# Choosing the experts of twelve of sixteen token tiles inside the merge's tail, and making the token table and the first gather ahead of the weights' table

## What was changed

The choice of group and experts becomes a class that works on any run of tiles and writes what is chosen over the logits. It is called twice: for twelve tiles in the merge's tail, on VectorE between the reading of the third and of the fourth batch of logits, and for the last four tiles at the head of the route stage. The single table becomes two: token numbers first (32 products with 64 columns in fp32r), then the weights (32 products in plain fp32, so the weights are no longer split in two). The list of rows is made from the token table, and GpSimd starts the first gather inside the route stage; the expert stage no longer does. There the first rows are split after 3 of the expert's weight slices instead of after 6.

```diff
+class Choice:
+    def __init__(self, lg, work, desc):
+        n = lg.shape[1]
+        fields, at = {}, 0
+        for name, w in (("gm", 1), ("gk", NG), ("km", 1), ("gsel", NG), ("el", EPG), ("ek", EPG), ("el2", EPG), ("wide", NE)):
+            fields[name] = work[:, at * n:(at + w) * n].rearrange("p (t n) -> p t n", n=w)
+            at += w
+        self.n, self.lg, self.desc, self.fields = n, lg, desc, fields
+    def best(self, nc, link, vals, best, key, sel, n):
+        km = self.fields["km"]
+        link(nc.vector.tensor_reduce(best, vals, axis=AX.X, op=ALU.max))
+        link(nc.vector.tensor_tensor(key, vals, best.to_broadcast([P, self.n, n]), ALU.is_equal))
+        link(nc.vector.tensor_tensor(key, key, self.desc[:, 0:n].unsqueeze(1).to_broadcast([P, self.n, n]), ALU.mult))
+        link(nc.vector.tensor_reduce(km, key, axis=AX.X, op=ALU.max))
+        link(nc.vector.tensor_tensor(sel, key, km.to_broadcast([P, self.n, n]), ALU.is_equal))
+    def choose(self, nc, link):
+        lg, gm, gk, gsel, el, ek, el2, wide = self.lg, *(self.fields[k] for k in ("gm", "gk", "gsel", "el", "ek", "el2", "wide"))
+        self.best(nc, link, lg[:, :, 0:NG], gm, gk, gsel, NG)
+        link(nc.vector.tensor_tensor(wide.rearrange("p t (g e) -> p t g e", g=NG), lg[:, :, NG:].rearrange("p t (g e) -> p t g e", g=NG),
+                                     gsel.unsqueeze(3).to_broadcast([P, self.n, NG, EPG]), ALU.mult))
+        link(nc.vector.tensor_tensor(chosen(lg, "gap"), lg[:, :, 0:NG], gm.to_broadcast([P, self.n, NG]), ALU.subtract))
+        link(nc.vector.tensor_copy(chosen(lg, "group"), gsel))
+        link(nc.vector.tensor_reduce(el, wide.rearrange("p t (g e) -> p t e g", g=NG), axis=AX.X, op=ALU.add))
+        self.best(nc, link, el, chosen(lg, "m1"), ek, chosen(lg, "sel1"), EPG)
+        link(nc.vector.scalar_tensor_tensor(el2, chosen(lg, "sel1"), NEG, el, ALU.mult, ALU.add))
+        self.best(nc, link, el2, chosen(lg, "m2"), ek, chosen(lg, "sel2"), EPG)
+def chosen(lg, what):
+    at, n = {"group": (0, NG), "sel1": (NG, EPG), "sel2": (NG + EPG, EPG), "gap": (NG + 2 * EPG, NG), "m1": (2 * NG + 2 * EPG, 1),
+             "m2": (2 * NG + 2 * EPG + 1, 1)}[what]
+    return lg[:, :, at:at + n]
...
             over_steps(pool, step)
+            for j in range(EPG):
+                nc.gpsimd.memset(desc[:, j:j + 1], float(EPG - j)).then_inc(desc_made, 1)
...
                 for r in range(B * i + 2, min(B * i + 6, NT)):
                     low_row(r)
                 read_logits(i - 1)
+            links = [0]
+            def link(ins):
+                links[0] += 1
+                ins.then_inc(chain, 1)
+                dve.wait_ge(chain, links[0])
+            dve.wait_ge(logits, NBATCH - 1)
+            dve.wait_ge(desc_made, EPG)
+            Choice(lg[:, 0:NT - B, :], pb[:, 0:WORK * (NT - B)], desc).choose(nc, link)
             read_logits(NBATCH - 1)
-def route_phase(nc, lg, bounds, idx, weight, x1_pad, raw, load_raw):
+def route_phase(nc, lg, bounds, idx, weight, x1, raw, load_raw, xg, gathered):
...
+    LATE = BANK // P
     with Phase(nc, "r") as ph:
-        values = ph.sb("values", [P, 2, NT, 3, SLOTS], F32R)
+        tokens, weights = ph.sb("tokens", [P, 2, NT, SLOTS], F32R), ph.sb("weights", [P, 2, NT, SLOTS])
...
+        work, gexp = ph.sb("work", [P, WORK * LATE]), ph.sb("gexp", [P, NT, NG])
+        gsel, sel1, sel2 = (chosen(lg, what) for what in ("group", "sel1", "sel2"))
...
-        table = ph.ps("table", [P, 3 * SLOTS])[:]
+        token_table, weight_table = ph.ps("token_table", [P, SLOTS]), ph.ps("weight_table", [P, SLOTS])
...
-            follow(ptt(pair[:, 1, :].unsqueeze(2), pair[:, 0, :].unsqueeze(2), e2[:], ALU.mult))
-            nc.gpsimd.tensor_copy(pair_hi[:], pair[:]).then_inc(split_pair, 1)
-            pool.wait_ge(split_pair, 1)
-            ptt(pair_lo[:], pair[:], f(pair_hi[:]), ALU.subtract).then_inc(split_pair, 1)
+            ptt(pair[:, 1, :].unsqueeze(2), pair[:, 0, :].unsqueeze(2), e2[:], ALU.mult).then_inc(paired, 1)
+            pool.wait_ge(idx_made, 1)
+            pool.wait_ge(zeroed, 16)
+            pool.indirect_dma_start(out=xg[:], out_offset=None, in_=x1,
+                                    in_offset=bass.IndirectOffsetOnAxis(ap=idx[:, 0:1], axis=0)).then_inc(gathered, 16)
         @block.tensor
         def _(pe):
@@ -2244,12 +2306,17 @@
             nc.tensor.matmul(pp[:].rearrange("p e t -> p (e t)"), ones_r[:], upto[:].rearrange("p e t -> p (e t)"), start=False, stop=True).then_inc(product, 1)
             for q, (c, ts_of) in enumerate(QUARTERS):
-                pe.wait_ge(valued, q + 1)
-                pe.wait_ge(weighed, q + 1)
+                pe.wait_ge(in_row, q + 1)
+                pe.wait_ge(*((tokened, q + 1) if q < 2 else (tokened_late, q - 1)))
                 for t in range(ts_of.start, ts_of.stop):
-                    last = nc.tensor.matmul(table, rows[:, c, t, :], values[:, c, t].rearrange("p v n -> p (v n)"),
-                                            start=(c == 0 and t == 0), stop=(c == 1 and t == NT - 1))
-            last.then_inc(inverted, 1)
+                    last = nc.tensor.matmul(token_table[:], rows[:, c, t, :], tokens[:, c, t, :], start=(c == 0 and t == 0), stop=(c == 1 and t == NT - 1))
+            last.then_inc(listed, 1)
+            for q, (c, ts_of) in enumerate(QUARTERS):
+                pe.wait_ge(*((weighed, q + 1) if q < 2 else (weighed_late, q - 1)))
+                for t in range(ts_of.start, ts_of.stop):
+                    last = nc.tensor.matmul(weight_table[:], f(rows[:, c, t, :]), weights[:, c, t, :], start=(c == 0 and t == 0),
+                                            stop=(c == 1 and t == NT - 1))
+            last.then_inc(summed, 1)
...
             act.wait_ge(exp_in, 1)
-            nc.scalar.activation(gexp[:], gexp[:], ACT.Exp).then_inc(exp_out, 1)
+            nc.scalar.activation(gexp[:], chosen(lg, "gap"), ACT.Exp).then_inc(exp_out, 1)
             act.wait_ge(exp_in, 2)
             nc.scalar.activation(e2[:], e2[:], ACT.Exp).then_inc(exp_out, 1)
-            act.wait_ge(split_pair, 2)
-            for q, (c, ts_of) in enumerate(QUARTERS):
-                act.wait_ge(in_tile, c + 1)
+            act.wait_ge(casts, 3)
+            act.wait_ge(in_tile, 2)
+            for c, ts_of in QUARTERS[2:]:
                 for t in range(ts_of.start, ts_of.stop):
-                    last = nc.scalar.activation(values[:, c, t, 2, :], here[:, c, t, :], ACT.Copy, scale=pair_lo[:, c, t:t + 1])
-                    if (c, ts_of) == QUARTERS[-1]:
-                        last = nc.scalar.activation(values[:, c, t, 0, :], here[:, c, t, :], ACT.Copy, scale=token_f[:, t:t + 1])
+                    last = nc.scalar.activation(tokens[:, c, t, :], here[:, c, t, :], ACT.Copy, scale=token_f[:, t:t + 1])
+                last.then_inc(tokened_late, 1)
+            act.wait_ge(paired, 1)
+            for c, ts_of in QUARTERS[:2]:
+                for t in range(ts_of.start, ts_of.stop):
+                    last = nc.scalar.activation(weights[:, c, t, :], here[:, c, t, :], ACT.Copy, scale=pair[:, c, t:t + 1])
                 last.then_inc(weighed, 1)
...
-            def first_of_best(vals, best, key, sel, n):
-                link(red(best[:], vals, axis=AX.X, op=ALU.max))
-                link(tt(key[:], vals, over(best[:], n), ALU.is_equal))
-                link(tt(key[:], key[:], desc[:, 0:n].unsqueeze(1).to_broadcast([P, NT, n]), ALU.mult))
-                link(red(km[:], key[:], axis=AX.X, op=ALU.max))
-                link(tt(sel[:], key[:], over(km[:], n), ALU.is_equal))
-            first_of_best(lg[:, :, 0:NG], gm, gk, gsel, NG)
-            tt(gexp[:], lg[:, :, 0:NG], over(gm[:], NG), ALU.subtract).then_inc(exp_in, 1)
-            gate4 = gsel[:].unsqueeze(3).to_broadcast([P, NT, NG, EPG])
-            link(tt(wide[:], lg[:, :, NG:].rearrange("p t (g e) -> p t g e", g=NG), gate4, ALU.mult))
-            link(red(el[:], wide[:].rearrange("p t g e -> p t e g"), axis=AX.X, op=ALU.add))
-            first_of_best(el[:], m1, ek, sel1, EPG)
-            link(nc.vector.scalar_tensor_tensor(el2[:], sel1[:], NEG, el[:], ALU.mult, ALU.add))
-            first_of_best(el2[:], m2, ek, sel2, EPG)
-            tt(e2[:], m2[:], m1[:], ALU.subtract).then_inc(exp_in, 1)
-            link(tt(either[:], sel1[:], sel2[:], ALU.add))
+            Choice(lg[:, NT - LATE:, :], work[:], desc[:]).choose(nc, link)
+            dve.sem_inc(exp_in, 1)
+            gate4 = gsel.unsqueeze(3).to_broadcast([P, NT, NG, EPG])
+            tt(e2[:], chosen(lg, "m2"), chosen(lg, "m1"), ALU.subtract).then_inc(exp_in, 1)
+            link(tt(either[:], sel1, sel2, ALU.add))
...
-            for c, ts_of in QUARTERS:
+            for q, (c, ts_of) in enumerate(QUARTERS):
                 n = ts_of.stop - ts_of.start
                 tt(rows[:, c, ts_of], count_f[:].unsqueeze(1).to_broadcast([P, n, P]),
```

(74 more changed lines are left out.)

## The computation

```python
glog = (xt @ w_group + b_group)
pg = jax.nn.softmax(glog, -1)
gsel = jnp.argmax(glog, -1)
pg_sel = jnp.take_along_axis(pg, gsel[:, None], 1)[:, 0]
elog = (xt @ w_router + b_router).reshape(t, N_GROUPS, EXPERTS_PER_GROUP)
elog = jnp.take_along_axis(elog, gsel[:, None, None], 1)[:, 0]
pe = jax.nn.softmax(elog, -1)
topv, topi = lax.top_k(pe, TOP_K)
wts = pg_sel[:, None] * topv / jnp.sum(topv, -1, keepdims=True)
eid = (gsel[:, None] * EXPERTS_PER_GROUP + topi).reshape(-1)
```

## The kernel as it stood

| | |
|---|---|
| Time, median of 3 | 2612.86 us (2610.13 to 2613.41) |
| Profiled execution's own time | 2613.01 us |
| Its span | 2611.3 us |
| PE busy | 2455.9 us, 94% of the span |
| DVE busy | 1705.2 us, 65% |
| ACT busy | 1259.3 us, 48% |
| POOL busy | 438.9 us, 17% |
| Mean granted TensorE clock | 0.972 of full speed |
| Third batch of logits read by DVE | starts 1621.43 us, lasts 0.30 us |
| `r_here`, two DVE operations, one for each choice | start 1646.93 us, last 2.35 us together |
| `r_rows` / `r_values`, DVE, each operation | 1.22 us / 0.68 us |
| Last table value made by DVE | starts 1657.36 us |
| First index picked by POOL in the expert stage | 1661.88 us |
| First expert's products, start to start | 0.43 us until 1677.67 us, 0.23 us after |
| First weight split by ACT in the expert stage | 1661.87 us |

### One profiled run, no edit

The page is one execution under the profiler, slowest core; times in us unless marked ns, Lnnn a source line. Parts: engine busy times, 40 slices in busy tenths (PEclk is TensorE's granted clock), DMA queues, the critical chain, the costliest instruction groups (busy, mean ns, idle before and its releaser), DMA issues. The chain is left out here.

```text
span 2611.3 us, 41852 instructions
## 1 busy us (share of the span) xinstructions
PE 2455.9 (94%) x12559; PEld 2060.8 (79%) x12560; DVE 1705.2 (65%) x3389; ACT 1259.3 (48%) x2177; POOL 438.9 (17%) x536
## 2 busy tenths in 40 slices
PE   7999999889999999999999998599999999999990
PEld 6888888778888888887888886488888888888880
DVE  6666666667776777776544544785775657757856
ACT  5444333444544545445111113485775757757856
POOL 1111111110110101100233331111111111111110
PEclk9999999999999999999999999699999999999995
DMA  6333443576855657545544433687897779768947
GB/s 226 105 105 104 129 130 107 148 202 199 230 168 193 209 186 216 169 143 210 192 145 135 128 138 128 259 303 240 319 337 255 261 243 347 262 225 311 389 145 265
DMA packets 230539, 535.85 MB, mean 205 GB/s; under 512 B 26048, under 2 KB 92864, under 8 KB 228400
## 3 DMA queue, kind: packets, MB, share of 16 engines
q1 hardware_dynamic: 162000, 422.54, 46.7%
q0 software_dynamic: 16416, 56.57, 8.9%
q10 hardware_dynamic: 52032, 55.61, 6.1%
HBM read 415.63 MB, written 119.01 MB: 205 GB/s over the span
## 5 line engine op out<-in xcount | busy, mean ns | idle before, releaser
L2688 DVE TENSOR_TENSOR e_wl<-rw_raw,e_wh 128x1024 fp32r<-128x1024 f32 (+1 forms) x384 | 446.6, 1219 | 25.5 <-ACT e_wh L2601 25.3
L2601 ACT ACTIVATE e_wh<-rw_raw 128x1024 fp32r<-128x1024 f32 (+1 forms) x384 | 377.1, 1049 | 4.0 <-PEq L74 4.0
L1285 PE MATMUL b_pg<-b_g_wh,jb_w_low 128*128 128x512 f32 x1024 | 336.6, 402 | 2.0 <-DVE b_g_out L1498 1.1
L2551 PE MATMUL e_p_gu<-e_wh,e_xh 128*128 128x512 f32 (+1 forms) x784 | 310.6, 396 | 0.8 <-DVE e_xl L2693 0.8
L2553 PE MATMUL e_p_gu<-e_wl,e_xh 128*128 128x512 f32 (+1 forms) x784 | 306.3, 391 | 0.0
L2552 PE MATMUL e_p_gu<-e_wh,e_xl 128*128 128x512 f32 (+1 forms) x784 | 305.7, 390 | 0.0
L1285 PEld LDWEIGHTS b_pg<-b_g_wh,jb_w_low 128*128 128x128 f32 x1024 | 185.3, 190 | 36.6 <-issue 3.9
L1343 ACT ACTIVATE b_th<-b_t 128x512 fp32r<-128x512 f32 (+3 forms) x160 | 85.4, 534 | 264.2 <-PE b_t L1267 256.0
L1285 PE MATMUL b_pg<-b_g_wl,jb_w_low 128*128 128x512 f32 x512 | 204.7, 400 | 0.0
L1438 DVE TENSOR_SCALAR_CACHE_REDUCE b_sc<-b_s 128x512 f32<-128x512 f32 (+4 forms) x320 | 175.8, 580 | 33.3 <-PE b_s L1256 31.1
L402 PE MATMUL j_pg<-qkv_w_hi,j_xh 128*128 128x512 f32 (+1 forms) x512 | 192.1, 375 | 5.0 <-DVE qkv_w_lo L729 5.0
(11 more groups left out here) (410 smaller groups left out, 5476.0 us busy)
## 6 DMA issues: line engine op xcount, KB each, us to landing
rw_raw<-w_gate_up SPq DMA_DIRECT2D x256, 512.0 KB, 7.6
rw_raw<-w_down SPq DMA_DIRECT2D x128, 512.0 KB, 9.3
jb_w_low<-xt_hi SPq DMA_DIRECT2D x64, 512.0 KB, 3.7
jb_w_low<-xt_lo SPq DMA_DIRECT2D x64, 512.0 KB, 5.0
gates<-b_g_out ACTq DMA_DIRECT2D x64, 256.0 KB, 5.6
m_gt<-gates SPq DMA_DIRECT2D x16, 1024.0 KB, 9.2
jb_lead<-qk_hi SPq DMA_DIRECT2D x36, 256.0 KB, 6.7
jb_lead<-qk_lo SPq DMA_DIRECT2D x36, 256.0 KB, 7.5
```

What stands on the lines that cost most here:

```text
L1285: last = nc.tensor.matmul(pg[:], x_side, w_side, start=(q == 0), stop=(q == PASSES - 1))
L2551: nc.tensor.matmul(p_gu[p][:], xh[:, at], hi, start=(k == 0), stop=False)
L2601: nc.scalar.activation(wh[:, slot(e, s), :], raw[:, s:s + 1, :], ACT.Copy).then_inc(w_hi, 1)
L2688: nc.vector.tensor_tensor(wl[:, slot(e, s), :], raw[:, s:s + 1, :], f(wh[:, slot(e, s), :]), ALU.subtract).then_inc(w_lo, 1)
```

## Expected

The chain choosing, slots, table, gather was taken to bound the stretch before the first expert, with the weights' table holding the barrier. The first expert product comes 3.7 us earlier, experts perhaps lose a few tenths: 2609.2 us, range 2605.0 to 2613.4.

## On the chip

The edit hardly moved the run time (+0.21%).

The changed kernel takes 2618.0 us (median of 18, 2613.05 to 2620.92) against 2612.07 us for the kernel before (median of 18 in the same comparison, 2610.13 to 2617.19): ratio 1.0021, 95% interval [1.0014, 1.0028]. It is slower by about 5.9 us. The profiled execution took 2618.11 us with a span of 2616.4 us, 5.1 us longer than the span before; the mean granted clock is 0.972 in both.

What follows compares the result with a forecast made beforehand.

Steps and rivals of the forecast that it cites:

- 7.8 us at that pace, until 1664.5: Weights' table: 32 fp32 products are 64 passes, priced at the fold products' pace (eight rows, 0.98 us).
- the strongest way to slower: Both tables: TensorE stays at half clock after its idle, 64 passes take about 15 us, time about 2616 us.
- the 1.7 us of the choice: Merge's tail: moving twelve tiles' choice into VectorE's idle 5.56 us saves 1.7 us net.
- The argument that set it aside: Against half clock in the tables: the first expert's products quickened from 0.43 to 0.23 us after about 3 us.
- the three chances: Whole kernel: faster by over 0.2% 0.21, within 0.2% 0.72, slower by over 0.2% 0.07.
- the gap: Merge's tail: VectorE's idle 5.56 us, which twelve tiles' choice at 6.3 us overruns by about 0.7 us.
- The list of rows came later than forecast: Route stage, after the token table: list ready near 1656.7 us rather than 1660.8 us.
- Behind the barrier the sum: Expert stage, opening near 1665.4: three weight slices at about 1.15 us each plus x's split, first product near 1670.8.
- a few tenths: Experts: as long as before, perhaps a few tenths of a us lost where VectorE splits the remaining weight slices.

## Afterwards

### Why the prediction was wrong

The prediction was 2609.2 us (2605.0 to 2613.4), with 0.07 for slower by over 0.2%. Measured were 2618.0 us and a ratio of 1.0021. The first expert product was forecast 3.7 us earlier than before and came 3.95 us later.

**The main cause: TensorE's work in front of the last barrier grew from 32 products to 96 passes, all at half clock.** The single table before took both halves of each weight along with the token number, in products of 192 columns at 0.235 us each. The new kernel needs 32 token products and then 32 fp32 products of two passes each: 7.04 us and 13.89 us, at a granted clock of 0.50 throughout. The barrier to the expert stage comes after the last of them. So the gather starts 4.0 us earlier and its wait of 11.61 us is gone, but the expert stage opens 11.1 us later, and the first expert product comes at 1678.47 us against 1674.52 us. With the weights' table made in one pass per product, its low halves left out, the table took 7.01 us, the first expert product came at 1672.10 us and the kernel took 2611.59 us instead of 2618.0 us; against the kernel before the ratio was 0.9991 [0.9981, 1.0]. Halving this one cost removes the whole loss.

**The step that failed: the weights' table was priced at "7.8 us at that pace, until 1664.5".** The count of 64 passes was right, the pace was not. The price of a pass, 0.122 us, came from fold products that ran at full clock in the merge's tail, and it was applied to a place where the neighbouring rows, the old table's, show half clock: a granted clock of 0.50, and weight loads of 333 ns against 190 ns where the clock is full. At half clock the passes took 0.217 us. With 28 wide products (512 columns) put between the two tables the clock was full, and the same 64 passes took 7.25 us; so the term was close for a clock that the kernel doesn't get, and 6.1 us too small for the one that it gets. These are 6.1 of the 8.8 us by which the forecast was missed. The prediction named this case as the strongest way to slower (about 15 us for the passes, 2616 us in all). The case came true: 13.89 us and 2618.0 us. That its sum came so near is partly luck: it had 1.1 us too much for the passes and still held the 1.7 us of the choice, which did not come.

**The argument that set it aside did not carry over.** It said that the first expert's products quickened after about 3 us, and took that as a sign that a continuous run would quicken too. Those products have 512 columns. The tables' products have 64, and through 20.8 us of back-to-back work the clock did not leave 0.50. The wide products added for the test rose to full clock, as the expert's do. The runs don't separate what in the products makes the difference. The 0.07 should have been the largest of the three chances.

**The choice in the merge's tail brought nothing, where 1.7 us were expected.** Twelve tiles took the 6.3 us forecast. But the four tiles left in the route stage took 5.5 us, not 4.5 us. Of this, 0.6 us is one copy that took 0.76 us instead of 0.19 us, and about 0.5 us are two operations more in the new chain: with all 16 tiles back in the route stage it took 7.37 us, where the old chain took 6.90 us. And in the changed kernel the clock fell to half in the last batch of logits (0.77 on average from the third batch to the fourth, against 1.00 before), so that the fourth batch came 7.50 us after the third instead of 5.86 us. Of five profiled kernels with the choice in the merge four show this. In the fifth, where the clock held until later, the distance was 6.69 us, 0.8 us over the gap as forecast, and the operation behind the choice stood 14.73 us after the third batch instead of 15.30 us: a gain of 0.6 us at best. In the two profiled kernels without it the distance was 5.86 and 5.85 us. Whether the choice has anything to do with the fall is open; TensorE's own work is the same in all.

**The list of rows came later than forecast, but no cost hung on it.** It was ready at 1658.74 us, not near 1656.7 us. Of this, 0.9 us is a slip in the sum: 32 products at 0.235 us from 1649.4 us end at 1656.9 us, and in the kernel before the list was ready 0.7 us behind the table's end (1660.12 to 1660.84 us). The table also began 1.6 us later than forecast, since the choice brought nothing, and then ran 0.7 us quicker. TensorE was its limit as expected: 32 products in 7.04 us. The gather was hidden in full, but it no longer mattered, since the barrier came last.

**Behind the barrier the sum held.** From ScalarE's first weight to the first expert product 5.4 us were forecast and 5.5 us measured. Another 0.9 us is lost in the first tile, where the prediction allowed a few tenths: twelve of its products ran at 0.43 us each instead of eight, and the second turn of x starts 4.85 us later than before (1692.21 us against 1687.36 us). With the 0.3 us left after that, this makes up the 5.1 us between the spans. How many products of the first tile run at half clock changes from kernel to kernel (8 to 15 in the profiles of the experiments), so these 0.9 us are not shown to belong to the change.

With the choice of all 16 tiles back in the route stage, the rest as changed, the kernel took 2623.82 us (2.7 us of it a clock that fell in an earlier stage), so the move of the choice isn't the cause of the loss.

### What to carry to other kernels

Price a short series of products by rows at the clock of its own neighbourhood, not by the best rows of the same kind elsewhere, and expect a rise of the clock only where products of the same shape show one. When a chain is cut to let one consumer start early, look at what the barrier waits for: here the gather started 4 us earlier, and the work sent behind it held everyone else for 14 us. Splitting one product of 192 columns into two of 64 made neither much cheaper, since each product has its own weight load: at half clock one of 64 columns took 0.22 us where one of 192 took 0.235 us, and the weight loads filled 6.93 of the token table's 7.04 us.

### What I had not expected of the hardware

- **Continuous work at half clock.** 96 passes of 64 columns ran back to back for 20.8 us at a granted clock of 0.50. With six wide products (512 columns) spread among the 64 passes of the weights' table it stayed at 0.50 as well, for 16.5 us. Yet when 28 wide products stood directly ahead, the passes kept full clock for all of their 7.2 us, in the one profile taken. In the Trainium skill, "TensorE: Matmul & The Clock Gate", section "What's actually happening", the half-rate clock is the default and activity releases it; the two levels agree with this trace (0.50 and 1.00), but here TensorE was busy throughout and the granted clock stayed at 0.50.
- **Idle time and the clock.** With 26 wide products put ahead of the token table, the clock fell at the end of the 2.6 us of idle time behind them. In a kernel that differed only further on it outlasted 3.37 us at the same place, and fell 1.7 us later, while TensorE was busy.
- **fp32 is two passes here.** 32 products appear as 64 weight loads and 64 matmuls of 64 columns. "FP8 and Floating Point Precision" of the Trainium skill, section "TensorE Precision Notes", speaks of 4 passes for true FP32; this trace shows two, and the measurement decides.
- **A copy held up by GpSimd.** VectorE's copy of 16 columns in the route stage took 0.76 us, where the copy of 48 columns in the merge took 0.19 us. It began while GpSimd was filling a tile of zeros and ended with it. All five profiled kernels with this copy of 16 columns show 0.76 us; with all 16 tiles in the route stage the copy, of 64 columns there, began only 0.07 us before the fill's end (1634.37 against 1634.44 us) and took 0.19 us. The timelines of the kernel after, VectorE and GpSimd:

```profile
1623.37 0.19 DVE L1587 COPY lg<-m_pb 128x48 f32<-128x48 f32 x1
...
1632.66 0.76 DVE L1587 COPY lg<-r_work 128x16 f32<-128x16 f32 x1
```

```profile
1632.44 0.95 POOL L2271 MEMSET r_zero<- 128x1024 f32 x1
```

The copy ends at 1632.66 + 0.76 = 1633.42 us, the fill at 1632.44 + 0.95 = 1633.39 us. "SBUF — State Buffer" of the Trainium skill, section "Who interferes with whom", calls the ports that VectorE and GpSimd share an exclusive lock; the trace agrees for this copy. The operation with two inputs just before it (0.18 us from 1632.45 us) ran beside the fill without being stretched.
